# Values of two attentions projected by token tiles, and gate products ahead of a meeting, in a two-layer hybrid mixer

### What is the reference?

```python
# latent attention: ckv = rmsnorm(u @ w_kv) (width 256)
k_nope = ckv @ c_w_uk                  # 4 heads x 128
v      = ckv @ c_w_uv                  # 4 heads x 128
y_c    = softmax(scores(q, k)) @ v
# differential attention
v      = u @ w_in[d_v]                 # 4 heads x 128, from width 1024
y_d    = rmsnorm((softmax1 - lam * softmax2) @ v) * (1 - lam_init)
# merge, with gates from u as well
merged = sum(sigmoid(u @ w_gates[i]) * (y_i @ w_branch[i]) for i in range(4)) @ w_out
```

### What does the change do?

The values of the latent (`ukv`, first 6 steps) and differential attention (`d_v`) are projected with 128 tokens as the stationary operand and 512 or 256 columns of weights as the moving one, so that they come out with tokens on the partitions; the transposes and the phase `prep_d` go. ScalarE copies each tile straight to `v_tok`. TensorE no longer waits for the other engines at the end of the differential projections: it does the 20 head products, the first chunk into bank 6, then meets, then does the scores. One wait for that chunk's eviction is added, and the background's buffers move.

```diff
+        self.width = {"d_v": 256, "ukv": 2 * BW}.get(name, nt * P)
+    def by_tokens(self, j):
+        return self.name == "d_v" or self.name == "ukv" and j < NT
...
-        gemm(Group(l, "ukv", 1, 8, 2, False, "ckv", "copy", [8, 9, 10, 11, 16, 17, 18, 19]))
+        gemm(Group(l, "ukv", 1, NT + HEADS, 2, False, "ckv", "copy", NT * [0] + [16, 17, 18, 19]))
...
-             Group(l, "d_v", 2, 2, KD, False, "u", "copy", 8))
-        phases.append(("prep_d", l, None))
+             Group(l, "d_v", 2, NT, KD, False, "u", "copy", 0))
...
 # chunk_product (TensorE)
+                tokens = g.by_tokens(j)
+                if g.name == "ukv" and not tokens:
+                    j -= NT - HEADS
                 for w, xx in ((0, x_hi), (0, x_lo), (1, x_hi)):
+                    if tokens:
+                        n_cols = min(g.width, BW)
+                        last = nc.tensor.matmul(ps[:, 2 * (t % 2), 0:n_cols], xx[:, k, j * P:(j + 1) * P],
+                                                wv[w][:, k, 0:n_cols], start=(k == 0 and w == 0 and xx is x_hi),
+                                                stop=(k == g.kc - 1 and w == 1))
+                        continue
...
 # gemm_unit (TensorE)
-                    if g.name == "ukv" and HEADS <= j < HEADS + 3:
...
-                        transposes(v_blocks("prep_c", g.layer)[2 * (j - HEADS):2 * (j - HEADS) + 2])
...
 # attend (TensorE)
-                products = begun.pop() if begun else fill_products(g, FILL_BANK)
+                products = begun.pop() if begun else fill_products(g, FILL_BANK, 6 if kind == "d" else None)
...
-                if kind == "a":
-                    fill(plan.head - EARLY)
+                if kind != "c":
+                    fill(plan.head - (EARLY if kind == "a" else 0))
                     ph.meet()
                 scores(0)
                 for i in range(len(jobs)):
...
-                    if i == 0 and kind != "a":
+                    if i == 0 and kind == "c":
                         fill(plan.head)
+                    if i == 1 and kind == "d":
+                        pe.wait_ge(acc_free[g.t0 % 2], g.t0 // 2 + 1)
                     if scored:
                         scores(i + 1)
...
 # phases (TensorE)
-                    kind == "prep_a"
+                    kind == "prep_a" or kind == "gemm" and arg[-1].name == "d_v"
                 ph.end_products(onward)
...
 # gemm_unit (ScalarE)
+                    elif g.by_tokens(j):
+                        act.wait_ge(acc_ready, t + 1)
+                        n_cols = min(g.width, BW)
+                        A(v_tok[:, j, n_cols * s:n_cols * (s + 1)], ps[:, 2 * (t % 2), 0:n_cols], ACT.Copy,
+                          scale=c_root[:, 0, j:j + 1] if g.name == "ukv" else 1.0).then_inc(acc_free[t % 2], 1)
```

More of the change, by code:

```diff
@@ L186, in plan @@
     background, b0 = {}, 0
-    for at, name, l, first, end, tile in ((0, "misc", 0, 8, 15, 4), (0, "d_k", 0, 15, 21, 20), (0, "up0", 0, 21, 32, 0),
-                                          (1, "misc", 1, 8, 15, 4), (1, "d_k", 1, 15, 21, 20),
+    for at, name, l, first, end, tile in ((0, "misc", 0, 8, 15, 4), (0, "d_k", 0, 15, 21, 8), (0, "up0", 0, 21, 32, 0),
+                                          (1, "misc", 1, 8, 15, 4), (1, "d_k", 1, 15, 21, 8),
                                           (1, "up0", 1, 21, 24, 0)):
@@ L417, in back_raw @@
         def back_raw(bk, slot):
+            if bk.tile == 8:
+                return words(24 if slot else 8, UNIT)
             return words(bk.tile, 2 * UNIT)[:, slot * UNIT:(slot + 1) * UNIT]
         def back_part(bk, slot):
-            return words(bk.tile, 2 * UNIT + 1024)[:, 2 * UNIT + slot * 512:2 * UNIT + slot * 512 + 512].rearrange(
+            first = UNIT if bk.tile == 8 else 2 * UNIT
+            return words(bk.tile, first + 1024)[:, first + slot * 512:first + slot * 512 + 512].rearrange(
                 "p (s n) -> p s n", s=2)
@@ L1055, in chunk_product @@
                 spans = [(0, CTX_LEN, TOK)] if g.lat else [(0, 0, TOK // 2), (1, TOK // 2, TOK)]
-                wv = [w[:, 0:g.kc * g.nt * P].rearrange("p (k n) -> p k n", k=g.kc) for w in (w_hi[slot], w_lo[slot])]
+                wv = [w[:, 0:g.kc * g.width].rearrange("p (k n) -> p k n", k=g.kc) for w in (w_hi[slot], w_lo[slot])]
+                tokens = g.by_tokens(j)
+                if g.name == "ukv" and not tokens:
+                    j -= NT - HEADS
                 for w, xx in ((0, x_hi), (0, x_lo), (1, x_hi)):
+                    if tokens:
[4 more added lines that the diff above has]
+                        continue
                     for b, a0, a1 in spans:
@@ L1400, in transposes, with fill_products @@
                     n.tr += 1
-            def fill_products(g, fill_bank):
+            def fill_products(g, fill_bank, first_bank=None):
                 x_hi, x_lo = X[g.x]
@@ L1417, in fill_products @@
                                 for m, (w, xx) in enumerate(((0, x_hi), (0, x_lo), (1, x_hi))):
-                                    last = nc.tensor.matmul(ps[:, fill_bank, 0:cols.stop - cols.start],
+                                    bank = first_bank if first_bank is not None and not (v or j or half) else fill_bank
+                                    last = nc.tensor.matmul(ps[:, bank, 0:cols.stop - cols.start],
                                                             wv[w][:, k, j * P:(j + 1) * P], xx[:, k, cols],
@@ L1757, in gemm_unit @@
                         A(tile_at(C_SQ[at], g.lat), acc(t % 2, g.lat), ACT.Square).then_inc(c_split, 1)
[L1758 to L1764, removed]
+                    elif g.by_tokens(j):
[3 more added lines that the diff above has]
+                          scale=c_root[:, 0, j:j + 1] if g.name == "ukv" else 1.0).then_inc(acc_free[t % 2], 1)
+                    elif g.name == "ukv":
+                        continue
                     elif g.kind in ("copy", "sigmoid"):
@@ L2078, in fill_evict @@
                     tile, cols = c // g.halves, fill_cols(g, c % g.halves)
-                    A(space[:, tile, cols], ps[:, FILL_BANK, 0:cols.stop - cols.start],
+                    bank = 6 if kind == "d" and c == 0 else FILL_BANK
+                    A(space[:, tile, cols], ps[:, bank, 0:cols.stop - cols.start],
                       ACT.Copy).then_inc(acc_free[t % 2], 1)
@@ L2311, in gemm_unit @@
                     if g.name == "ukv" and j == 0:
-                        n.tr += NT
                         ropes([g], 0)
@@ L2347, in gemm_unit @@
                             latent_mean(g.layer, 0)
-                    elif g.name == "ukv" and j >= HEADS:
+                    elif g.name == "ukv" and not g.by_tokens(j):
                         dve.wait_ge(c_rstd, g.layer + 1)
```

### What does the profiler show before the change?

One profiled execution on the slowest core, in us unless ns is written; L12 is line 12 of the kernel. 1 busy time (PEld: TensorE's weight loads), 2 busy tenths in 40 slices (PEclk: granted clock), 3 DMA queues, 4 the chain that ended last, 5 costly groups with the idle time before them and its releaser, 6 DMA issues. The chain is left out here.

```text
span 3191.0 us, 46191 instructions
## 1 busy us (share of the span) xinstructions
PE 3092.1 (97%) x18272; PEld 2788.7 (87%) x18272; DVE 1689.7 (53%) x3073; ACT 1158.7 (36%) x1963; POOL 223.7 (7%) x185
## 2 busy tenths in 40 slices
PE   8999999999999999999999999999999999899999
PEld 7999978998898889999999988877777887788887
DVE  4644466433366776763222575547544578664334
ACT  5233244333313544222212442435443236442223
POOL 0001100100020020000000010110100210100000
PEclk8999999999999999999999999999999999999999
DMA  9402411310242024531222453141321521443333
GB/s 297 127 30 68 136 40 28 126 60 27 80 165 63 31 80 150 165 108 51 75 66 59 148 166 95 57 142 39 108 67 40 185 73 41 146 145 98 106 88 103
DMA packets 353231, 309.32 MB, mean 97 GB/s; under 512 B 40638, under 2 KB 329356, under 8 KB 351756
## 3 DMA queue, kind: packets, MB, share of 16 engines
q1 hardware_dynamic: 331022, 240.65, 25.3%
q10 hardware_dynamic: 22014, 65.99, 5.6%
HBM read 272.89 MB, written 33.29 MB: 96 GB/s over the span
## 5 line engine op out<-in xcount | busy, mean ns | idle before, releaser
L1059 PE MATMUL ps<-u_hi,w_hi 128*128 128x384 f32 (+1 forms) x2040 | 589.0, 351 | 4.5 <-issue 3.0
L1059 PE MATMUL ps<-u_hi,w_lo 128*128 128x384 f32 (+1 forms) x2040 | 583.0, 348 | 0.0
L1059 PE MATMUL ps<-u_lo,w_hi 128*128 128x384 f32 (+1 forms) x2040 | 582.7, 348 | 0.0
L2291 DVE TENSOR_TENSOR w_lo<-w_raw,w_hi 128x2048 fp32r<-128x2048 f32 x129 | 297.6, 2307 | 349.7 <-ACT w_hi L1713 346.0
L1059 PEld LDWEIGHTS ps<-u_hi,w_hi 128*128 128x128 f32 x2040 | 369.8, 188 | 27.2 <-issue 7.3
L1059 PEld LDWEIGHTS ps<-u_hi,w_lo 128*128 128x128 f32 x2040 | 372.7, 188 | 18.6
L1059 PEld LDWEIGHTS ps<-u_lo,w_hi 128*128 128x128 f32 x2040 | 372.6, 188 | 17.9
L1418 PE MATMUL ps<-u_hi,w_hi 128*128 128x384 f32 (+1 forms) x816 | 305.5, 374 | 9.7 <-ACT space L2079 7.6
L1713 ACT ACTIVATE w_hi<-w_raw 128x2048 fp32r<-128x2048 f32 x129 | 246.0, 1907 | 147.4 <-issue 67.0
L1418 PE MATMUL ps<-u_hi,w_lo 128*128 128x384 f32 (+1 forms) x816 | 296.4, 363 | 0.2
L1418 PE MATMUL ps<-u_lo,w_hi 128*128 128x384 f32 (+1 forms) x816 | 295.3, 362 | 0.0
(11 more groups left out here) (320 smaller groups left out, 5256.9 us busy)
## 6 DMA issues: line engine op xcount, KB each, us to landing
w_raw<-in_w_in SPq DMA_DIRECT2D x288, 256.0 KB, 3.8
w_raw<-in_w_gate_up SPq DMA_DIRECT2D x176, 256.0 KB, 3.9
space<-in_w_mod SPq DMA_DIRECT2D x40, 1024.0 KB, 5.3
w_raw<-in_w_down SPq DMA_DIRECT2D x114, 192.0 KB, 2.9
w_raw<-in_w_branch SPq DMA_DIRECT2D x64, 256.0 KB, 3.7
w_raw<-in_w_out SPq DMA_DIRECT2D x48, 256.0 KB, 3.7
m_scratch<-space ACTq DMA_DIRECT2D x3, 3072.0 KB, 10.7
space<-m_scratch ACTq DMA_DIRECT2D x3, 3072.0 KB, 10.2
```

Of the source, the lines that this page charges most:

```text
L1059: last = nc.tensor.matmul(ps[:, 2 * (t % 2) + b, 0:a1 - a0], wv[w][:, k, j * P:(j + 1) * P], xx[:, k, a0:a1], start=(k == 0 and w == 0 and ...
L2291: V.tensor_tensor(w_lo[slot][:, :], w_raw[slot][:, :], w_hi[slot][:, :].bitcast(F32), ALU.subtract).then_inc(w_lo_done, 1)
```

### What were the times without the change?

| | |
|---|---|
| measured | 3194.18 us, median of 3 (3191.39 to 3194.52) |
| profiled execution | 3193.18 us, span 3191.0 us |
| TensorE (PE) busy | 3092.1 us, 97%, 18272 matmuls |
| weight loads (PEld) | 2788.7 us, 87% |
| VectorE (DVE) | 1689.7 us, 53% |
| ScalarE (ACT) | 1158.7 us, 36% |
| granted TensorE clock | 0.995 |

### Did it help?

The edit hardly moved the run time (+0.16%).

The changed kernel took 3199.48 us (median of 12 runs, 3195.44 to 3203.78), the kernel before 3194.66 us (median of 12 on the same occasion, 3191.39 to 3199.72): a ratio of 1.0016, 95% interval 1.0009 to 1.0024. It is slower by about 5 us, outside the range of 3184 to 3195. Its profiled execution took 3198.67 us, with a span of 3196.8 us.

A forecast was written before the change was run, and what follows sets the result against it. TensorE, busy 97% of the span, was taken as the bound. Latent values 4.2 us saved, differential values 2.0 lost, the meeting about 0.8 saved: 3 to 4 us, so 3190.5 us, range 3184 to 3195.

The forecast's parts named there:

- The sum: Whole kernel, TensorE's time alone: 4.2 us saved, 2.0 lost, about 0.8 saved, giving 3 to 4 us, 0.1%.
- The swap: Differential attention's meeting: gate products fill 4.9 us, softmax is uncovered; layer 1 gains about 0.2 us, layer 0 about 1.3.
- a new wait: Differential attention, wait for the first eviction: takes back some 0.4 us in each layer.
- Latent values: Latent projection: transposes gone (2.6 us), columns worth 0.2, ScalarE some 0.7 late; net about 2.1 us a layer saved.
- Differential values: Differential projection: 192 matmuls of 384 columns become 288 of 256, a loss of 1.0 us a layer.
- The signs of both projections: Value projections: latent saves about 2.1 us a layer, differential loses 1.0 us a layer.
- the transposes left the path: Latent values: three groups of eight transposes a layer, 2.6 us in a layer, gone.
- The strongest way to slower: Uncovered softmax and late ScalarE evictions in both projections stall TensorE 5 us more per layer than counted: 3201 us.
- That the projections by token tiles made the kernel slower: Rival from the experiments: with the head products put back, still 3194 us or more; no chance given.
- That the half clock needs the products by token tiles: Rival from the experiments: half clock comes with token-tile products ahead of it, not with the wait; no chance given.

### Why was the prediction wrong?

**The main cause.** The change is slower because the 20 gate products that covered the first softmax of each differential attention were moved ahead of the first scores. TensorE then waits 3.18 us in layer 0 and 4.57 us in layer 1 with nothing to do, and around the end of each wait it runs at half clock for 6.8 us (from 1.2 us behind the end in layer 0, from 1.3 us ahead of it in layer 1): products of 384 columns start 0.32 us apart and not 0.17. With only the order put back, and all of the projection by token tiles kept, the kernel took 3189.1 us against 3194.2 before (0.9979, 0.9970 to 0.9988). So the order turned a gain of 5 us into a loss of 4 to 5. In the kernel before, with its transposes and meetings kept, the same move alone cost 13.0 us.

**How that splits.** The whole change took 3197.9 us; beside it, with the waits filled by products that nothing reads, 3194.0. These 3.8 us are put down to the clock, since no wait was shortened: from the first to the second scores there are 3.96 and 6.25 us with the waits filled, 3.88 and 6.13 without. The Trainium skill, page "TensorE: Matmul & The Clock Gate", section "Terms", puts the penalty at the throttled time times the share of the clock that is missing; by it, 13.6 us at half would be an estimate of 6.8 us. The measured 3.8 decides: TensorE also waits for other engines in these stretches, and a wait gets no longer at half clock (the one ahead of layer 1's third scores is 0.81 us in the change and 1.53 in the kernel before); and the kernel with the waits filled had half clock of its own ahead of layer 0's first scores (1000.6 to 1004.0). The rest, from 3194.0 to the 3189.1 us of the order put back (run on another occasion, with the kernel before at 3193.9 and 3194.2), is the order without those stretches, the uncovered waits above all: in the two profiles the stretch from the last background product to the same gate product or score some 10 us behind the second scores is 3.2 us (layer 0, 18.67 to 15.45) and 3.0 us (layer 1, 22.24 to 19.26) shorter with the order put back.

**The step that failed: the clock.** The sum took the wait behind the first scores as a swap: 4.9 us of transposes and meetings filled, about as much softmax uncovered. The swap itself was sized well. From the last background product to the second scores layer 0 gained 1.5 us (9.42 to 7.90) and layer 1 0.1 (11.37 to 11.25), and 1.3 and 0.2 were forecast. What was missing is that the swapped times are not alike. The old stretch of 4.9 us had 24 transposes in it, with gaps of under 1 us, and the profile before shows full clock behind it; the new one is empty. The step that failed is that everything behind the uncovered wait was priced at full speed, and what the wait does to the clock was put at nothing. From the second scores to the branch product, where I had nothing but 0.4 us a layer for a new wait, layer 0 lost 4.3 us (144.1 to 148.4) and layer 1 3.4 (104.9 to 108.3).

Of these 7.7 us, 4.6 were lost within about 12 us of the second scores, with the clock at half around the uncovered waits. The other 3.1 us were lost in two later stretches of 3.4 us at half clock, behind waits of 1.50 us (layer 0) and 2.29 us (layer 1) that the kernel before has too, with full clock behind them. That the order caused these two is not shown: with the order put back the kernel has both and is still 5 us faster than the one before, and a second profile of the change has only the one in layer 1.

**The terms that were mis-sized.** Latent values: 1.5 us a layer saved, 2.1 forecast; ScalarE's first eviction is 1.25 us late and not 0.7, since it issues two table loads and a weight split first. Differential values: 1.26 us a layer lost, 1.0 forecast. Together the projections gave 0.4 us where 2.2 were forecast. The wait for the first eviction ahead of the third scores lengthens that gap by 0.4 to 0.5 us (0.70 to 1.09 us in layer 0, 1.53 to 2.02 in layer 1, with the order put back), as forecast; but in layer 1 half clock stood behind it. In layer 0's branch product the reload of sums that had been stored away landed 1 us later after its issue than before, and the stretch from there on took 0.9 us more; nothing in the change explains it. And the terms of the sum as they stand (4.2 less 2.0, then 0.2 and 1.3 less twice 0.4) give 2.9 us, where the forecast took 3.7.

**What was right.** The signs of both projections (3.0 us saved, 2.5 lost in the two layers), the size of the swap, and that the transposes left the path. The strongest way to slower was given at 3201 us, close to the time, by stalls from the uncovered softmax and late evictions. The place was right; but the waits were already in the sum, and what was added was slow work behind them.

**The rivals.** That the projections by token tiles made the kernel slower is excluded: with them kept and the order put back it was faster than before. That the half clock needs the products by token tiles is excluded too: the kernel before, with only the order changed, has waits of 3.2 and 4.6 us, the same steps of 0.32 us behind them, and takes 13.0 us more (1.0037, 1.0024 to 1.0050).

**What stays open.** With the order put back the kernel gained 5.2 us where 8.7 was expected, and its profile shows four stretches of about 3.4 us at half clock that the one of the kernel before has not. Two lie where the attentions begin. The one in layer 1 follows the new wait (2.02 us). The one in layer 0 had no wait ahead of it, only 16 products of one column and a gap of 0.26 us. The kernel before kept its clock at that place, but lost it behind the same 16 products in layer 0's FFN (gap 0.29 us), and with the order alone changed it lost it behind 16 such products and 8 transposes in layer 1. So this fall doesn't need the change. The other two are the later ones named above; a wait of 2.3 us at the end of layer 1's differential attention stands in every kernel, with half clock behind it in all profiles but the one of before. Which short waits cost the clock differs even between the two profiles of the change, and why was not tried. The other kernels have one profile each: the times are medians of several runs, but the rows show one execution.

### What carries over to other kernels?

A gap that is filled elsewhere is worth what it costs there: before moving work ahead of a meeting, look at which wait it covered, and price the uncovered wait with what follows it, not alone. A busy share doesn't show a slow clock; compare the granted clock and the number of matmuls in windows of equal length behind each new wait. Here the better order was to meet at once and keep the cover behind the scores: 3189.1 us in place of 3197.9.

### What did the runs show of the hardware?

TensorE's clock fell to half within or just behind waits of 3.18, 4.57, 3.21 and 4.60 us, and behind one of 2.02. Behind a wait of 1.5 us in layer 0 it fell in one profile of the change and not in the other. It also fell with no gap over 0.33 us ahead of it, within 1.9 us of the end of 16 one-column products that took 1.84 us: in the FFN of the kernel before, and where an attention begins in three of the edited kernels. The Trainium skill, page "TensorE: Matmul & The Clock Gate", section "HAM oscillation — how this bites in real kernels", tells of a kernel whose every wait for data is followed by work at half clock; this case's trace agrees for the two waits behind the first scores (3.18 and 4.57 us, with a granted clock of 0.50 and 0.51 in the windows around their ends). It also fits that filling a wait with useless products kept the clock at 1.00 over 12 and 15 us. At half clock 384 columns took 0.320 us from start to start, at full clock 0.173; 256 columns by token tiles took 0.120.
